# Expert slots of a mixture-of-experts loop, the down products of one slot issued behind the gate and up products of the next

**Profiler page.** One profiled execution on the slowest core, in us unless ns is written; L12 is line 12 of the kernel. 1 busy time (PEld: TensorE's weight loads), 2 busy tenths in 40 slices (PEclk: granted clock), 3 DMA queues, 4 the chain that ended last, 5 costly groups with the idle time before them and its releaser, 6 DMA issues.

```text
span 914.5 us, 12496 instructions
## 1 busy us (share of the span) xinstructions
PE 804.0 (88%) x3920; PEld 571.7 (63%) x3921; DVE 561.4 (61%) x722; ACT 405.1 (44%) x449; POOL 92.6 (10%) x160
## 2 busy tenths in 40 slices
PE   2799999999999999469980599999999999999983
PEld 0476777878687787248850466666666666666641
DVE  1466475655557473763668566776676677667647
ACT  5225454545535452651322245444555544455513
POOL 3000211112021111130004000000000000000124
PEclk9999999999999999699995699999999999999997
DMA  8918385583939473500018994966999999999363
GB/s 320 350 48 257 91 284 161 212 240 133 329 93 323 111 261 102 226 27 1 1 57 307 342 400 179 332 242 229 350 365 367 358 370 366 373 365 369 123 233 145
DMA packets 130196, 215.86 MB, mean 236 GB/s; under 512 B 4666, under 2 KB 55930, under 8 KB 130179
## 3 DMA queue, kind: packets, MB, share of 16 engines
q1 hardware_dynamic: 127300, 205.17, 64.4%
q0 software_dynamic: 2880, 10.49, 3.1%
HBM read 195.72 MB, written 45.09 MB: 263 GB/s over the span
## 4 chain that ended last, share of the span: by engine, by line
PE 78%; DVE 8%; DMA 7%; SPq 2%; issue 2%; POOL 2%; ACT 1%; POOLq 0%; DVEq 0%; ACTq 0%
PE z L782 41%; PE fill_ps L1425 18%; PE z L1425 13%; DMA ada_w<-in_ada_w 2%; DMA x_slot<-slots_in 2%; PE fill_ps L1342 2%; DMA exp_w<-in_exp_w_down 1%; PE fill_ps L912 1%; DVE exp_w L766 1%; PE fill_ps L1348 1%; SPq L962 1%; PE z L883 1%; POOL slots_in L477 1%; DVE hid L742 1%; DVE h_T L1188 1%
## 5 line engine op out<-in xcount | busy, mean ns | idle before, releaser
L446 DVE TENSOR_TENSOR w_lo<-exp_w,w_hi 128x1024 fp32r<-128x1024 f32 x148 | 173.0, 1220 | 64.9 <-ACT w_hi L442 63.0
L442 ACT ACTIVATE w_hi<-exp_w 128x1024 fp32r (+1 forms) x148 | 154.7, 1058 | 65.4 <-PE z L782 49.3
L782 PE MATMUL z<-exp_w,hidT 128*128 x288 | 128.3, 598 | 2.1
L782 PE MATMUL z<-w_hi,x_slotT_hi 128*128 128x512 f32 x288 | 121.6, 422 | 2.5 <-DVE x_slotT_lo L717 2.5
L782 PE MATMUL z<-w_hi,x_slotT_lo 128*128 128x512 f32 x288 | 114.7, 398 | 0.0
L782 PE MATMUL z<-w_lo,x_slotT_hi 128*128 128x512 f32 x288 | 113.7, 395 | 0.0
L782 PEld LDWEIGHTS z<-exp_w,hidT 128*128 128x128 f32 x288 | 53.2, 190 | 66.6 <-issue 66.6
L553 ACT ACTIVATE y_slot<-z 128x1024 f32<-128x1024 f32 x18 | 18.5, 1026 | 141.7 <-PE z L782 141.7
L1425 PE MATMUL fill_ps<-h_hi,wp_hi 128*128 128x512 f32 x192 | 77.0, 401 | 2.4 <-DVE h_lo L1194 2.4
L1425 PE MATMUL fill_ps<-h_lo,wp_hi 128*128 128x512 f32 x192 | 76.6, 399 | 0.0
L1425 PE MATMUL fill_ps<-h_hi,wp_lo 128*128 128x512 f32 x192 | 76.2, 397 | 0.0
(11 more groups left out here) (272 smaller groups left out, 1337.8 us busy)
## 6 DMA issues: line engine op xcount, KB each, us to landing
exp_w<-in_exp_w_gate SPq DMA_DIRECT2D x20, 2048.0 KB
exp_w<-in_exp_w_up SPq DMA_DIRECT2D x20, 2048.0 KB
exp_w<-in_exp_w_down SPq DMA_DIRECT2D x20, 2048.0 KB
ada_w<-in_ada_w SPq DMA_DIRECT2D x12, 2048.0 KB, 9.0
slots_in<-zeros SPq DMA_DIRECT2D x7, 2048.0 KB, 12.8
w_pair<-in_sb_w_qkv SPq DMA_DIRECT2D x24, 512.0 KB, 5.3
x_slot<-slots_in SPq DMA_DIRECT2D x20, 512.0 KB, 11.5
slots_out<-y_slot SPq DMA_DIRECT2D x18, 512.0 KB, 4.4
```

Source lines behind the costliest of these rows:

```text
L442: act.activation(w_hi[:, u % RING, :].unsqueeze(1), raw_unit(b, u), ACT.Copy).then_inc(hi_ready, 1)
L446: dve.tensor_tensor(w_lo[:, u % RING, :].unsqueeze(1), raw_unit(b, u), w_hi[:, u % RING, :].bitcast(F32).unsqueeze(1), ALU.subtract).then_ ...
L782: return pe.matmul(out, lhsT, rhs, start=start, stop=stop, skip_group_check=True)
```

**Old kernel.**

| what | value |
|---|---|
| median of 3 runs | 916.16 us |
| span of the profiled execution | 914.5 us |
| PE busy | 804.0 us (88%) |
| DVE busy | 561.4 us (61%) |
| ACT busy | 405.1 us (44%) |
| slot loop, about | 515 to 879 us of the span |
| PE busy, 690 to 730 us | 39.61 of 40 us, granted clock 1.00 |
| DMA in the same stretch | share 1.01, 365 GB/s |

**Task.**

```python
def _grouped_moe(h, router_w, router_bias, w_gate, w_up, w_down):
    ...                      # each token is sent to 2 of 16 experts, with a weight each
    # for each expert e and the rows h_e that were sent to it:
    #   y_e = (silu(h_e @ w_gate[e]) * (h_e @ w_up[e])) @ w_down[e]
    # gate and up are 1024 x 512, down is 512 x 1024, all float32
```

**Modification.** Gate and up products of slot j now stand ahead of the down products of slot j-1. The order on TensorE in one turn of the loop is gate of j, transposes of hid of j-1 and of the rows of slot j+1, up of j, down of j-1. The loop runs from 1; the gate and up products of slot 0 stand ahead of it, the last transposes and down products behind it. `hid` and `hidT` are made in one piece instead of two, VectorE makes `hid` and splits the next slot's rows in the middle of the next gate's `w_lo` units, and the issuing engine's waits follow the new order.

```diff
@@ -393,32 +393,56 @@
         load_expert(sp, 2, 1, 1, None)
         sp.wait_ge(slots_known, 1)
         n = sp.value_load(slot_tab[0:1, TAB_N:TAB_N + 1], min_val=NE, max_val=MAX_SLOTS)
-        with sp.Fori(0, n) as j:
+
+        def next_of(j):
+
             after = sp.value_load(slot_tab[0:1, bass.ds(j + TAB_F, 1)], min_val=2, max_val=NE)
             then = sp.value_load(slot_tab[0:1, bass.ds(j + TAB_F + 1, 1)], min_val=2, max_val=NE)
             fetch = sp.value_load(slot_tab[0:1, bass.ds(j + TAB_G, 1)], min_val=2, max_val=NE - 1)
-
-            def fetch_over(i):
-
-                sp.wait_ge(exp_loaded[i], 16 * (j + 2))
-                sp.nop(nofuse=True)
-                load_expert(sp, i, fetch, fetch % 2, then != after)
-
+            return fetch, then != after
+
+        def fetch_over(i, j, fetch, cond):
+
+            sp.wait_ge(exp_loaded[i], 16 * (j + 2))
+            sp.nop(nofuse=True)
+            load_expert(sp, i, fetch, fetch % 2, cond)
+
+        def load_slot(j):
+
+            sp.wait_ge(x_slotT_mm, j)
+            sp.nop(nofuse=True)
+            sp.dma_start(x_slot[:, :], slots_in[bass.ds(j * P, P), :]).then_inc(x_slot_loaded, 16)
+
+        def store_slot(j):
+
+            sp.wait_ge(y_slot_kept, j + 2)
+            sp.nop(nofuse=True)
+            sp.dma_start(slots_out[bass.ds(j * P, P), :], y_slot[:, :]).then_inc(y_slot_stored, 16)
+
+        first = next_of(0)
+        sp.wait_ge(lo_ready, RING)
+        fetch_over(0, 0, *first)
+        load_slot(2)
+        sp.wait_ge(lo_ready, 2 * RING)
+        fetch_over(1, 0, *first)
+        with sp.Fori(1, n) as j:
+            before, now = next_of(j - 1), next_of(j)
             sp.wait_ge(lo_ready, (2 * RING) * j + RING)
-            fetch_over(0)
+            fetch_over(0, j, *now)
+            load_slot(j + 2)
             sp.wait_ge(lo_ready, (2 * RING) * (j + 1))
-            fetch_over(1)
-            sp.wait_ge(x_slotT_mm, j + 2)
-            sp.dma_start(x_slot[:, :], slots_in[bass.ds((j + 2) * P, P), :]).then_inc(x_slot_loaded, 16)
-            sp.wait_ge(y_slot_kept, j + 2)
-            sp.dma_start(slots_out[bass.ds(j * P, P), :], y_slot[:, :]).then_inc(y_slot_stored, 16)
-            sp.wait_ge(down_ready, j + 2)
-            fetch_over(2)
-
+            fetch_over(1, j, *now)
+            sp.wait_ge(down_ready, j)
+            sp.nop(nofuse=True)
+            fetch_over(2, j - 1, *before)
+            store_slot(j - 1)
+
+        store_slot(n - 1)
         sp.wait_ge(x_slot_loaded, 16 * (n + 2))
-        for i in range(3):
-            sp.wait_ge(exp_loaded[i], 16 * (n + 2))
         sp.nop(nofuse=True)
+        for i, count in enumerate((n + 2, n + 2, n + 1)):
+            sp.wait_ge(exp_loaded[i], 16 * count)
+            sp.nop(nofuse=True)
         sp.dma_start(g_fin, io["final_norm_g"].unsqueeze(0).to_broadcast([P, D])).then_inc(rows_loaded, 16)
         for t in range(NT):
             sp.wait_ge(y_ready, t + 1)
@@ -533,9 +557,9 @@
         act.wait_ge(table_set, 2)
         act.activation(zero_a[:, :], eps1[:, :], ACT.Copy).then_inc(y_slot_kept, 1)
         act.wait_ge(y_slot_kept, 1)
-        with act.Fori(0, n) as j:
-            act.wait_ge(table_set, j + 2)
-            act.activation(zero_a[:, :], eps1[:, :], ACT.Sigmoid).then_inc(table_set, 1)
+
+        def up_and_next_gate(j):
+
             b = slot_expert(act, j) % 2
             act.wait_ge(exp_loaded[1], slot_fetched(act, j))
             for u in range(RING):
@@ -548,10 +572,21 @@
             for u in range(RING):
                 act.wait_ge(unit_used, (2 * RING) * j + RING + u + 1)
                 hi_unit(act, b, u)
-            act.wait_ge(down_ready, j + 2)
+
+        def keep_y(j):
+
+            act.wait_ge(down_ready, j + 1)
             act.wait_ge(y_slot_stored, 16 * (j + 1))
             act.activation(y_slot[:, :], z[:, 1024:2048], ACT.Copy).then_inc(y_slot_kept, 1)
-        act.wait_ge(table_set, n + 2)
+
+        up_and_next_gate(0)
+        with act.Fori(1, n) as j:
+            act.wait_ge(table_set, j + 1)
+            act.activation(zero_a[:, :], eps1[:, :], ACT.Sigmoid).then_inc(table_set, 1)
+            up_and_next_gate(j)
+            keep_y(j - 1)
+        keep_y(n - 1)
+        act.wait_ge(table_set, n + 1)
         act.activation(zero_a[:, :], eps1[:, :], ACT.Sqrt).then_inc(table_set, 1)
         for t in range(NT - 1):
             act.wait_ge(x2_ready, t + 1)
@@ -727,28 +762,40 @@
         dve.wait_ge(scattered, 16 * 2 * NT)
         dve.tensor_copy(zero_f[:, :], eps1[:, :]).then_inc(hid_ready, 1)
         keep_slotT(0)
-        with dve.Fori(0, n) as j:
+
+        def rest_of_up(j):
+
             b = slot_expert(dve, j) % 2
             for u in range(RING):
                 dve.wait_ge(hi_ready, (2 * RING) * j + RING + u + 1)
                 lo_unit(dve, b, RING + u)
 
+        def keep_hidT(j):
+
+            dve.wait_ge(hidT_mm, j + 1)
+            dve.tensor_copy(hidT[:, :, :], fill_ps[:, 0, :].rearrange("p (k c) -> p k c", c=P)).then_inc(hidT_kept, 1)
+
+        def gated(j):
+
             dve.wait_ge(gate_sig, j + 1)
             dve.tensor_tensor(sig[:, :], sig[:, :], zb(0), ALU.mult).then_inc(sig_step, 1)
-            dve.wait_ge(sig_step, j + 1)
-            dve.wait_ge(unit_used, (2 * RING) * (j + 1))
-            for a in range(2):
-                cols = slice(a * FE // 2, (a + 1) * FE // 2)
-                dve.tensor_tensor(hid[:, cols], sig[:, cols], zb(1)[:, cols], ALU.mult).then_inc(hid_ready, 1)
-            for a in range(2):
-                dve.wait_ge(hidT_mm, 2 * j + a + 1)
-                dve.tensor_copy(hidT[:, 2 * a:2 * a + 2, :],
-                                fill_ps[:, a, 0:2 * P].rearrange("p (k c) -> p k c", c=P)).then_inc(hidT_kept, 1)
-            keep_slotT(j + 1)
             b = slot_expert(dve, j + 1) % 2
             for u in range(RING):
+                if u == RING // 2:
+                    dve.wait_ge(sig_step, j + 1)
+                    dve.wait_ge(unit_used, (2 * RING) * (j + 1))
+                    dve.tensor_tensor(hid[:, :], sig[:, :], zb(1), ALU.mult).then_inc(hid_ready, 1)
+                    keep_slotT(j + 1)
                 dve.wait_ge(hi_ready, (2 * RING) * (j + 1) + u + 1)
                 lo_unit(dve, b, u)
+
+        rest_of_up(0)
+        gated(0)
+        with dve.Fori(1, n) as j:
+            rest_of_up(j)
+            keep_hidT(j - 1)
+            gated(j)
+        keep_hidT(n - 1)
 
         dve.wait_ge(rows_loaded, 64)
         for t in range(NT + 2):
@@ -885,46 +932,62 @@
 
         pe.wait_ge(x_slot_loaded, 16)
         turn_slot(range(KD)).then_inc(x_slotT_mm, 1)
-        pe.transpose(fill_ps[:, 0, 0:P], ident[:, :], ident[:, :]).then_inc(down_ready, 1)
         pe.wait_ge(slots_known, 1)
         n = pe.value_load(slot_tab[0:1, TAB_N:TAB_N + 1], min_val=NE, max_val=MAX_SLOTS)
-        with pe.Fori(0, n) as j:
+
+        def half_in(j, i):
+
+            for u in range(RING):
+                pe.wait_ge(lo_ready, (2 * RING) * j + i * RING + u + 1)
+                for k in range(UK * u, UK * (u + 1)):
+                    cols = slice((k - UK * u) * FE, (k - UK * u + 1) * FE)
+                    acc(zb(i), x_slotT_hi[:, k, :], w_hi[:, u, cols], start=(k == 0))
+                    acc(zb(i), x_slotT_hi[:, k, :], w_lo[:, u, cols])
+                    mm = acc(zb(i), x_slotT_lo[:, k, :], w_hi[:, u, cols], stop=(k == KD - 1))
+                mm.then_inc(unit_used, 1)
+
+        def turn_hid(j):
+
+            pe.wait_ge(hid_ready, j + 2)
+            for k in range(KF):
+                mm = pe.transpose(fill_ps[:, 0, k * P:(k + 1) * P], hid[:, k * P:(k + 1) * P], ident[:, :])
+            mm.then_inc(hidT_mm, 1)
+
+        def next_slot(j):
+
+            pe.wait_ge(x_slot_loaded, 16 * (j + 2))
+            turn_slot(range(KD)).then_inc(x_slotT_mm, 1)
+
+        def out(j):
+
             b = slot_expert(pe, j) % 2
-            fetched = slot_fetched(pe, j)
-            pe.wait_ge(x_slotT_kept, j + 1)
-            pe.wait_ge(hid_ready, 2 * j + 1)
-
-            for i in range(2):
-                for u in range(RING):
-                    pe.wait_ge(lo_ready, (2 * RING) * j + i * RING + u + 1)
-                    for k in range(UK * u, UK * (u + 1)):
-                        cols = slice((k - UK * u) * FE, (k - UK * u + 1) * FE)
-                        acc(zb(i), x_slotT_hi[:, k, :], w_hi[:, u, cols], start=(k == 0))
-                        acc(zb(i), x_slotT_hi[:, k, :], w_lo[:, u, cols])
-                        mm = acc(zb(i), x_slotT_lo[:, k, :], w_hi[:, u, cols], stop=(k == KD - 1))
-                    mm.then_inc(unit_used, 1)
-
-            pe.wait_ge(x_slot_loaded, 16 * (j + 2))
-            turn_slot(range(KD // 2))
-            for a in range(2):
-                pe.wait_ge(hid_ready, 2 * j + a + 2)
-                for k in range(2):
```

(27 more changed lines are left out.)

**Outcome.** New time over old: 1.0123, so slower.

The changed kernel takes 927.05 us (median of 4 runs, 925.36 to 931.71) against 916.38 us before: a ratio of 1.0123, 95% interval 1.0096 to 1.0151. It is slower by 10.7 us.

The account below looks back on a forecast made before the run. TensorE was taken to bound the slot loop, with a turn of 20.02 us. The terms -7.7 + 5.5 + 3.5 + 0.6 + 1.0 = +2.9 gave about 919 us; predicted 918.8 us, range 913 to 924.

Parts of the forecast that it names:

- turns: Slot loop on TensorE: hidden hid and hidT waits, less one more crossing, give roughly 0.45 us for each of 17, 7.7 us.
- the tail: Behind the loop: the store before the last is only some 8 us ahead, delaying first gather and first mixing; about 1 us.
- head of the loop: Before slot 1: 5.5 us of up products move behind its rows' landing, and about 3.5 us of their split is uncovered.
- last `hid`: Loop's far end: the last hid transposes and the undivided copy are uncovered, about 0.6 us more than before.
- should only eat into that lead: Weight transfers, at full share at 365 GB/s from 650 us: requested early enough to absorb turns half a microsecond shorter.
- The other side: Loop and head: free crossing, slot 1's rows landing earlier; 9.7 us against about 6, so 912.5 us; faster by over 0.2%: 0.22.

**Why the prediction was wrong.**

The prediction was 918.8 us in a range of 913 to 924 (its terms add up to 916.16 + 2.9 = 919.1); 927.05 was measured. The direction was right, and so was the reason that the ends of the loop would cost more than the turns give, but one term of the sum, the tail, was too small by nearly an order of magnitude. Term by term, predicted and measured: turns -7.7 and -10.5 us, head of the loop +9.0 and +10.5, last `hid` +0.6 and +0.6, tail +1.0 and +10.1.

**The main cause: the first gather.** The kernel gathers the rows of each token's first expert behind the store of the last slot but one, and mixes them while it waits for the last store and the second gather. With the down products moved behind the next slot's gate and up products, that store comes 8.6 us ahead of the last one (870.38 and 879.00 us) instead of 20. The first gather lands 10.5 us behind the last down product, and 16 records of mixing run after it, with nothing left to hide behind; the mixing of the second gather starts 19.8 us behind the last down product instead of 9.4. From the last down product to the end of the span 45.9 us passed instead of 35.8. Leaving out this gather and its products took 1.2% (about 11 us) off the changed kernel and 0.16% (1.5 us) off the kernel before: some 9.4 of the 11 us between the kernels. With the old order put back at the head of the loop alone the kernel took 921.09 us at a tail of 45.4 us; with the old order put back at the end too it took 914.56 us at a tail of 36.1 us.

**The step that failed** is "the first gather ends later and the first mixing products with it: about 1 us". That the gather would end later, and even the lead of the store (predicted 8 us, measured 8.6), were right; the term was mis-sized, and it had no working. It is about the price of the lateness alone: the first mixing starts 10.6 us behind the last down product, 1.2 us later than the second mixing started before. What it leaves out is the work that lost its cover. The 16 records take 7.1 us at full clock (879.84 to 886.98 before). They took 9.2 us: TensorE had been idle for 10.6 us and its granted clock stood at 0.50, 1.2 GHz, for their first 3.8 us; with products whose result is never read in that wait it was 1.00 and they took 7.0 us. 1.2 and 9.2 us are the 10.4 us by which the second mixing starts later. The gather and the last store also slowed each other. The gather's fifth transfer landed 8.94 us after its issue, with that store and a 512 KB load of `final_norm_g` in flight; the fifth of the second gather, with no store beside it, took 5.6 us. The store was issued at 879.00 us and took 7.7 us, so that the second gather was issued only at 887.46 us, 9.9 us behind the last down product instead of 4.9; without the first gather the store took 2.90 us, with the same load beside it. The Trainium skill, DMA: Bandwidth & Descriptors, section Issuing engines are not separate DMA queues, says that transfers started by different engines run on the same 16 DMA engines and interleave; the trace agrees, with 7.7 us for the store beside GpSimd's gather and 2.90 us without it.

**Gain of a turn: right kind, under-sized.** Predicted were 0.57 us of waiting hidden less 0.1 us for one more crossing from transposes to other products, 0.45 us for each of 17 turns, 7.7 us. Measured: 20.02 us before, 19.37 after in the turns of the middle, and over all 17 turns 340.0 and 329.4 us, so 10.5 us in all. The crossing cost nothing to be seen: the 12 transposes and the hand-off take 1.22 us, less than the 1.32 counted.

**Price at the head: right but for the clock.** Predicted 5.5 us for the up half behind the landing of slot 1's rows and 3.5 us for the uncovered split of these rows into their two parts, 9.0 together. Measured: the wait for the landing grew from 1.56 to 7.31 us, 5.75 more, and the split held TensorE for 3.33 us. The part left out was the clock, which fell in the longer idle: the 8 transposes took 1.62 us (527.99 to 529.61) instead of 0.87, and the 24 up products behind them 6.46 us instead of about 5.7. That is 1.5 us more, 10.5 in all.

**Price of the last hid: right.** Predicted 0.6 us more than before. The last down products start 1.64 us after the first of the hid transposes (868.84 to 870.48), of which 0.44 are the transposes, so 1.2 us are uncovered; before, 0.57 us of waiting stood there, so it is 0.6 us more.

So the loop's account is -10.5 for the turns, +10.5 at the head with its clock and +0.6 at the end: +0.6, as measured. The transfers did not eat the gain: in the changed loop they ran at 376 to 381 GB/s (stretches of 40 us from 650 to 810 us) with PE busy throughout, where they ran at 365 to 369 before, so the prediction's "should only eat into that lead" held.

**The other side** that the prediction named, 912.5 us, needed the crossing free (it was) and slot 1's rows landing some microseconds earlier. They took 16.89 us after the issue, 16.73 before; that did not come.

**What stays open.** With slot 0 finished before slot 1 begins, as before, and the overlap begun a slot later, 5.9 us of the loss remained at a tail of 45.4 us; with slot 17 run as before too the kernel is level with the one before (0.9991, 0.9978 to 1.0004), though 15 turns gain about 9.6 us. The entry of the overlap costs 3.3 us wherever it stands, since the split of the next slot's rows must wait for the up products that read the present ones. Behind that wait the clock cost another 1.5 us in both of these kernels, and nothing in the profile of the changed one. No kernel was tried that keeps the overlap and moves the gather or its mixing. Moving the 16 records alone behind the second gather could not give back the whole 10 us: with the store slowed by the gather, the second gather's first rows land about 14.2 us behind the last down product (887.46 + 4.4 us), where it was 9.3 before.

**What to carry to other kernels.**

When one stage of a pipelined loop is deferred by an iteration, list what its output releases behind the loop, and price the work that was done in the shadow of the last wait: it comes back at its full length, not at the length of the delay. Fill and drain are a fixed price (here 10.5 and 0.6 us in the loop and 10 in the tail) against a gain per turn (about 0.62 us), so the number of turns (17) has to be set against it first. And look at the clock on the far side of each new idle stretch.

**What the runs showed of the hardware.**

The granted clock behind a short wait differs between executions. The changed kernel waits 3.33 us for the split ahead of slot 1. In its own profile the clock stayed at 1.00 (stretch 538 to 542 us, then 542 to 546):

```profile
538.00:542.00 4.00, 2.60 (x11) 2.16 (x12) 3.50 (x4) 0.76 (x1) 0.00 (x0) 1.00 1.05 388
542.00:546.00 4.00, 4.00 (x23) 3.32 (x23) 3.27 (x3) 3.04 (x4) 0.00 (x0) 1.00 0.29 109
```

With the first gather left out, which changes nothing in this stretch, the same wait of 3.33 us was followed by the lower level:

```profile
538.00:542.00 4.00, 2.41 (x6) 1.93 (x7) 3.69 (x4) 0.00 (x0) 0.00 (x0) 0.52 1.05 388
542.00:546.00 4.00, 4.00 (x13) 3.14 (x12) 1.22 (x1) 1.85 (x2) 0.00 (x0) 0.62 0.30 109
```

and the loop took 352.3 us instead of 349.6. Of six profiled executions with this wait of 3.33 us the clock stayed at 1.00 behind it in three and fell in three. This may be one source of the changed kernel's wider spread (925.4 to 931.7 us in four runs, 915.6 to 916.8 before): its slowest run had a mean clock of 0.943, the others 0.948 to 0.950. Where it lost the clock no trace shows. The Trainium skill, TensorE: Matmul & The Clock Gate, section Part 1: The HAM clock gate, says that the throttled state is the default and that activity releases it; both idle stretches of this kernel, 7.3 us at the head and 10.6 us in the tail, agree with it: each was followed by a granted clock of 0.50.

A gather on GpSimd also has a range, from the issue of one transfer of 128 rows to its landing: 4.3 us for the first of five in the kernel without the first gather, 5.6 to 6.3 us for the slowest behind its own predecessors with no store beside them, and 8.9 us for the fifth beside a store and a load of 512 KB each.
